# Projecting q, k and v from x itself, with 1/rms applied afterwards, in a hybrid attention, pooling and MoE block

## The chip, the cores and the metric

The kernel runs on one core of one Trainium2 chip. Its time is that of one execution on the device, in microseconds (us). TensorE does matrix products and writes to PSUM (8 banks of 128 x 512 float32 here), VectorE, ScalarE and GpSimd do elementwise work, and SyncE issues most of the DMAs. Everything computed is float32; an operand called fp32r below is a float32 tile in the form that a faster matrix product takes.

## The reference

One decoder layer on x of 256 tokens by 1024 channels (`norm1_g` and so on are gains):

```python
h = rmsnorm(x, norm1_g)                      # x * rsqrt(mean(x*x) + EPS) * g, per token
u, q, k, v, g_pool, g_attn = split(h @ w_in) # 512, 512, 512, 512, 1024, 1024 columns
q = rmsnorm(q per head of 64, q_norm_g); k = rmsnorm(k per head of 64, k_norm_g)
pool_out = pool_mixer(u) @ w_pool_up         # trailing means over 2, 4, 8, 16 tokens
attn_out = stick_breaking_attention(q, k, v) @ w_attn_up
x = x + (sigmoid(g_pool) * pool_out + sigmoid(g_attn) * attn_out) @ w_out
x = x + moe(rmsnorm(x, norm2_g))             # top 4 of 32 experts, 12 MB of weights each
```

Since 1/rms is one number for each token, h @ w is the same as (x * g) @ w with each token's row multiplied by its 1/rms afterwards. The head norm of q divides by the rms of q itself, so there a token's 1/rms cancels, but for EPS: with q' the projection without 1/rms, and r the token's mean square plus EPS, the head norm is q' * rsqrt(mean(q'*q') + EPS * r).

## The kernel before, in words

The five engines run written-out programs of their own, each strictly in order, and are tied by semaphores (`wait_ge` on one side, `then_inc` on the other). There is no planner: what is late is decided by where an instruction stands in its engine's program.

**Precision.** A matrix product of float32 is made from three faster ones. Each operand is split: ScalarE rounds it (`w_hi`, `act_in[:, 0]`), VectorE subtracts that from the original and keeps the remainder (`w_lo`, `act_in[:, 1]`); `mm3` (L1117) multiplies hi by hi, hi by lo and lo by hi. So each block of weights needs a DMA, a ScalarE copy (L545) and a VectorE subtraction (L702 to L734, shown as L704) before TensorE can use it.

**Weights.** The combined projection comes in blocks of 1024 x 512, 2 MB each, in the order q, k, v, u, gp0, gp1, pool_up, ga0, ga1, attn_up, out0, out1 (block numbers 0 to 11). `load_block` (L305) brings each in two halves of 256 columns, 1 KB for each row and partition; five raw buffers and two rounded ones are used in turn, and `used(b, h)` (L260) tells which semaphore frees them. `pieces(b)` (L278) tells in how many parts a block is split: four for block 0 and two for the others.

**The start.** SyncE loads the two tiles of x (128 tokens each, 512 KB), the gains as rows, block 0 and then the rest. ScalarE squares x with a running sum (L534), VectorE turns the sums into means (L719), GpSimd raises them to the power -0.5 (L470), VectorE scales x (`xn`, L722), TensorE transposes it in 16 pieces into banks 0 to 3 (L1113), and ScalarE and VectorE evacuate it with the gain of the channel, now one per partition, into the two parts of `act_in` (L556, L740). The evacuations stand between the four pieces of block 0 in both programs, then block 1 follows. After its one power GpSimd writes the constants (masks, identities, -1 triangles, iotas; L472 to L488), waits for the transposes, zeroes `kz` (L491), and waits for q's and k's head sums, for a power of 16 columns each (L495).

**q, k, v.** `project` (L1137) runs the three in turn, 96 matmuls of 256 columns each: the first 256 output columns over all k for both token tiles, then the other 256 for tile 0 and tile 1. ScalarE squares the result of q and k (L565), VectorE sums by head (L752), makes the means, waits for GpSimd's power and multiplies (`qn`, `kn`, L757); after q's multiplication it splits block 2. TensorE transposes `qn` after k's projection and `kn` between the two halves of v's (L1180, L1181). VectorE evacuates these with their gains: two instructions for q (L765), then half of block 3, then four for k (`kz`, L775), then the other half. ScalarE copies v out (L569). TensorE waits for all six q/k pieces and both of v (L1184, L1185) before the units.

**The units and what follows.** Some 20 units (u, gates, pool, attention heads between them) take 120 us, TensorE nearly always busy; the gates read `act_in`. Then come w_out, the second norm, the router and the experts, which stream their weights until the end.

Of the kernel before, what the change touches and what calls it, by code (L numbers as in the profile page):

```python
# [5 lines left out]
P = 128  # L6
# [18 lines left out]
def hybrid_block_kernel(nc, x, norm1_g, w_in, q_norm_g, k_norm_g, w_pool_grp, pool_scale, w_pool_up,  # L25
# [28 lines left out]
    with ExitStack() as ctx:  # L54
# [61 lines left out]
        mix_in = nc.alloc_sbuf_tensor_at("mix_in", [P, 2, 2, PAIRS, S], F32R, offset=ring_at + PR_AT * BW * 4)  # L116
        act_in = nc.alloc_sbuf_tensor_at("act_in", [P, 2, KD, S], F32R, offset=scratch_at)
# [5 lines left out]
        out_sb = gate_ring[:, 4:8, FH:2 * FH]  # L123
        act_f = act_in[:].rearrange("p a k n -> p a (k n)").bitcast(F32)
        hT = carve(scratch, 0, KD, S)
        kz = carve(scratch, 4096, HEADS, S)
        xn = carve(scratch, 4096, T, D)
# [3 lines left out]
        spos = carve(scratch, 6912, 2, 384)  # L131
        stage_down = carve(scratch, 6144, D)[0:E]
# [65 lines left out]
        s_small, s_rw = sem("small_loaded"), sem("gains_loaded")  # L198
        s_bias = sem("biases_loaded")
# [10 lines left out]
        s_xn, s_xT, s_hTh, s_hT = sem("xn_ready"), sem("x_transposed"), sem("hT_hi"), sem("hT_ready")  # L210
# [49 lines left out]
        def used(b, h):  # L260

            if BLOCKS[b] in ("q", "k", "v"):
                return (s_first, b + 1) if h == 0 else (s_proj, 2 * b + 2)
            if BLOCKS[b] in ("out0", "out1"):
                return (s_first, b - 6) if h == 0 else (s_wo, 2 * b - 18)
# [11 lines left out]

        def pieces(b):  # L278

            n = 4 if b == 0 else 2  # L280
            before = 0 if b == 0 else 4 + 2 * (b - 1)
            return [(i * BW // n, BW // n, before + i + 1) for i in range(n)]
# [18 lines left out]
        def _(sp):  # L301
# [141 lines left out]
        def _(pool):  # L443
# [46 lines left out]
            pool.wait_ge(s_xT, 1)  # L490
            nc.gpsimd.memset(kz, 0.0).then_inc(s_kz0, 1)  # L491
            pool.wait_ge(s_kz0, 1)
            for n in range(2):
# [3 lines left out]
                pool.wait_ge(s_rstd, 2 + n)  # L497
            pool.wait_ge(s_mean, 4)
# [27 lines left out]
        def _(act):  # L526
            for r, src in ((ROW_Q, q_norm_g), (ROW_K, k_norm_g)):
                for half in range(2):
                    act.dma_start(rows[r:r + 1, half * HD:(half + 1) * HD], src).then_inc(s_rw, 16)


            for t in range(T):
                act.wait_ge(s_x[t], 16)
# [1048 lines left out]
```

## Time and profile before

| | us |
|---|---|
| three runs | 1101.73, 1103.54, 1104.43 (median 1103.54) |
| the profiled execution | 1101.13 |
| its span, first to last instruction | 1099.4 |
| TensorE busy in the span | 1006.6 (92%) |
| VectorE, ScalarE, GpSimd busy | 271.5, 170.3, 19.3 |
| moved by DMA | 431.09 MB, 392 GB/s |
| mean granted TensorE clock | 0.995 of 2.4 GHz |

The profile has five kinds of view that are used below. The chain of waits follows the end of the execution back: at each moment it names what the rest was waiting for. A timeline lists an engine's instructions in order of time and merges those that follow each other; in brackets stands how long the engine had been idle and what released it. A grouping by line gives count, total and mean. A list of waits says who waited for whom. A table by windows gives the busy time of every engine and the granted clock in each stretch. Durations in a timeline that holds several instructions run from the first's start to the last's end, so with pipelining their share is less than the duration of one.

### The profile page before, as it was taken

What the parts mean: (1) busy time and instruction counts of PE and PEld (TensorE: products, weight loads), DVE (VectorE), ACT (ScalarE), POOL (GpSimd) and SP (SyncE); (2) the same over time, 40 slices, a digit from 0 to 9 for tenths busy, and PEclk for the clock granted to TensorE, in tenths of its full rate; (3) what the DMA queues carried; (4) which work ended last, traced back from release to release, by engine and by line L of the source; (5) the groups of instructions that cost most, each with busy time, mean ns of one, the idle gap of its engine ahead of it and who ended that gap; (6) DMA issues with size and microseconds to landing.
All of it is one profiled execution on the core that took longest, in us unless ns stands there. A gap on an engine that the chain in (4) does not pass through costs nothing.

```text
span 1099.4 us, 14001 instructions
## 1 busy us (share of the span) xinstructions
PE 1006.6 (92%) x5709; PEld 481.7 (44%) x5709; DVE 271.5 (25%) x475; ACT 170.3 (15%) x244; POOL 19.3 (2%) x37
## 2 busy tenths in 40 slices
PE   6999998999999999999998898888888888888997
PEld 6989997333333333333333333333333233333332
DVE  5656786211111111111111111111111101111111
ACT  5477434110000000000000000000000000000001
POOL 3200001000000000000000000000000000000000
PEclk9999998999999999999999999999999999999999
DMA  9944669999999999999999999999999999999997
GB/s 316 330 128 133 233 238 374 429 423 424 425 429 426 427 426 422 426 425 427 427 427 428 427 424 427 427 425 426 427 426 426 424 426 427 426 429 426 426 425 296
DMA packets 63048, 431.09 MB, mean 392 GB/s; under 512 B 6364, under 2 KB 27376, under 8 KB 30224
## 3 DMA queue, kind: packets, MB, share of 16 engines
q1 hardware_dynamic: 63016, 430.75, 95.1%
q8 instruction: 17, 0.28, 0.1%
q14 instruction: 7, 0.06, 0.0%
q10 hardware_dynamic: 8, 0.00, 0.0%
HBM read 429.69 MB, written 1.05 MB: 392 GB/s over the span
## 4 chain that ended last, share of the span: by engine, by line
PE 49%; DMA 40%; DVE 5%; SPq 3%; issue 2%; ACT 1%; DVEq 0%
PE bank L1104 47%; DMA gate_ring<-in_w_gate_up_dram 36%; DMA down_ring<-in_w_down_dram 4%; SPq L350 2%; DVE area_x L1032 1%; PE bank L1430 1%; DVE area_x L704 1%; DVE area_x L1016 1%; DVE area_x L1017 1%; DMA raw<-in_w_in_dram 1%; SPq L414 0%; DVE area_m L704 0%; SPq L424 0%; DVE w_lo L704 0%; DVE area_x L1020 0%
## 5 line engine op out<-in xcount | busy, mean ns | idle before, releaser
L1104 PE MATMUL bank<-gate_ring,area_m 128*64 128x512 f32 x2048 | 458.9, 596 | 44.6 <-DMA gate_ring<-in_w_gate_up_dram 44.4
L1104 PEld LDWEIGHTS bank<-gate_ring,area_m 128*64 128x64 f32 x2048 | 145.3, 137 | 335.4 <-issue 258.9
L1104 PE MATMUL bank<-down_ring,area_x 128*64 128x512 f32 x1008 | 225.2, 596 | 17.4 <-DVE area_x L1032 12.2
L1016 DVE TENSOR_SCALAR area_x<-bank 128x512 f32<-128x512 f32 x28 | 19.4, 691 | 640.7 <-PE bank L1104 640.7
L1104 PEld LDWEIGHTS bank<-down_ring,area_x 128*64 128x64 f32 x1008 | 70.0, 137 | 153.7 <-issue 130.7
L1104 PE MATMUL bank<-area_m 128*128 128x128 bf16 (+5 forms) x976 | 116.2, 281 | 1.8 <-DVE area_m L704 1.1
L1104 PEld LDWEIGHTS bank<-area_m 128*128 128x128 bf16 (+4 forms) x976 | 73.5, 115 | 54.3 <-issue 49.9
L644 ACT ACTIVATE area_x<-area_x 128x512 f32<-128x512 f32 x28 | 17.6, 630 | 435.5 <-DVE area_x L1016 435.5
L652 ACT ACTIVATE area_m<-bank 64x512 f32<-64x512 f32 x56 | 33.1, 591 | 264.8 <-PE bank L1104 264.4
L1104 PE MATMUL bank<-w_hi,act_in 128*128 128x256 f32 x320 | 58.7, 284 | 1.5 <-DVE act_in L740 1.5
L1104 PE MATMUL bank<-act_in,w_hi 128*128 128x256 f32 x320 | 58.4, 284 | 0.0
L704 DVE TENSOR_TENSOR w_lo<-raw,w_hi 128x2048 fp32r<-128x2048 f32 (+1 forms) x26 | 54.5, 2122 | 7.0 <-ACT w_hi L545 6.9
L1104 PEld LDWEIGHTS bank<-w_hi,act_in 128*128 128x128 f32 x320 | 50.2, 192 | 1.9 <-DVE act_in L740 1.9
L1104 PEld LDWEIGHTS bank<-act_in,w_hi 128*128 128x128 f32 x320 | 49.8, 192 | 0.2 <-DVE area_m L835 0.2
L545 ACT ACTIVATE w_hi<-raw 128x2048 fp32r<-128x2048 f32 (+1 forms) x26 | 45.2, 1777 | 8.2 <-DMA raw<-in_w_in_dram 4.7
L1104 PE MATMUL bank<-act_in,w_lo 128*128 128x256 f32 x160 | 45.3, 283 | 0.0
L1104 PE MATMUL bank<-w_lo,act_in 128*128 128x256 f32 x160 | 45.3, 283 | 0.0
L1104 PEld LDWEIGHTS bank<-w_lo,act_in 128*128 128x128 f32 x160 | 30.7, 192 | 0.0
L1104 PEld LDWEIGHTS bank<-act_in,w_lo 128*128 128x128 f32 x160 | 30.7, 192 | 0.0
L1430 PE MATMUL bank<-ident,area_x 128*128 128x128 f32 x112 | 19.0, 292 | 8.7 <-DVE area_x L704 8.7
L1032 DVE COPY area_x<-bank 128x512 f32<-128x512 f32 x28 | 19.3, 691 | 26.3 <-PE bank L1430 26.3
L704 DVE TENSOR_TENSOR area_m<-bank,pair_gain 128x512 f32<-128x512 f32 x32 | 21.9, 683 | 5.2 <-PE bank L1104 5.2
(193 smaller groups left out, 472.1 us busy)
## 6 DMA issues: line engine op xcount, KB each, us to landing
gate_ring<-in_w_gate_up_dram SPq DMA_DIRECT2D x128, 2048.0 KB, 27.2
down_ring<-in_w_down_dram SPq DMA_DIRECT2D x126, 1024.0 KB, 21.3
raw<-in_w_in_dram SPq DMA_DIRECT2D x16, 1024.0 KB, 11.0
raw<-in_w_out_dram SPq DMA_DIRECT2D x4, 1024.0 KB, 5.6
raw<-in_w_pool_up_dram SPq DMA_DIRECT2D x2, 1024.0 KB, 11.7
raw<-in_w_attn_up_dram SPq DMA_DIRECT2D x2, 1024.0 KB, 5.1
early_down<-in_w_down_dram SPq DMA_DIRECT2D x2, 1024.0 KB, 9.4
area_x<-in_x_dram SPq DMA_DIRECT2D x2, 512.0 KB, 3.6
```

Source lines behind the costliest of these rows:

```text
L350: sp.dma_start(dst, w_gate_up[0, bass.ds(e, 1), 2 * c * P:2 * (c + 1) * P, :] .rearrange("a (p j) n -> p (a j n)", j=2)).then_inc(done, 16)
L545: nc.scalar.activation(w_hi[b % NHI][:, lo:lo + n], raw[b % NRAW][:, lo:lo + n], ACT.Copy) \
L644: nc.scalar.activation(sig, glu, ACT.Sigmoid, scale=ALPHA).then_inc(s_sig, 1)
L652: last = nc.scalar.activation(y_pair[half * SLOTS:(half + 1) * SLOTS, c * FH:(c + 1) * FH], y_b[c * SLOTS:(c + 1) * SLOTS, :], ACT.Copy)
L704: return nc.vector.tensor_tensor(o, a, b, op)
L1016: nc.vector.tensor_scalar(glu, glu_b[:], LIMIT, None, ALU.min).then_inc(s_glu, 1)
L1017: nc.vector.tensor_scalar(lin, lin_b[:], LIMIT, -LIMIT, ALU.min, ALU.max).then_inc(s_sr, 1)
L1032: nc.vector.tensor_copy(actT, t_b[:].rearrange("p (a n) -> p a n", n=P)).then_inc(s_actT, 1)
L1104: return nc.tensor.matmul(o, lhsT, rhs, start=start, stop=True, skip_group_check=True)
L1430: last = nc.tensor.transpose(t_b[:, c * P:(c + 1) * P], lin[:, lo + c % 2:lo + 2 * P:2], ident[:])
```

## The change

x is transposed as it lands, without 1/rms, and evacuated with norm1's gains into a tile `act_raw` that q, k and v are projected from. Block 0 comes in five pieces by rows of the weights (k = 0, 1, 2-3, 4-5, 6-7, all 512 columns), each with a semaphore, and q is projected k by k. The squares of x stand on ScalarE after the second and third piece, the mean on VectorE after the fourth; GpSimd's power and its constants keep their order. v gets 1/rms in its evacuation, q and k through the EPS of their head norms. For the gates a tile with 1/rms is made beside: GpSimd adds the two parts of `act_raw` (4 instructions of 128 x 512), VectorE puts 1/rms on a diagonal, TensorE spreads it over the partitions with a matmul, VectorE copies it with its sign turned, GpSimd multiplies (4 instructions) after q's power, ScalarE rounds (4) after k's squares and VectorE subtracts (4) between the first half of block 3 and `kz`. The loads of gains go to ScalarE's queue.

```diff
+        act_raw = nc.alloc_sbuf_tensor_at("act_raw", [P, 2, KD, S], F32R, offset=ring_at + PR_AT * BW * 4)
+        normed = nc.alloc_sbuf_tensor_at("normed", [P, KD * S], F32, offset=scratch_at + KD * S * 4)
...
+        FIRST_CHUNKS = [slice(0, 1), slice(1, 2)] + [slice(k, k + 2) for k in range(2, KD, 2)]
...
@@ SyncE @@
-            for r, src in ((ROW_G1, norm1_g), (ROW_G2, norm2_g), (ROW_PS, pool_scale)):
-                n = src.shape[1] // P
-                sp.dma_start(rows[r:r + n, :], src[0].rearrange("(k p) -> k p", p=P)).then_inc(s_rw, 16)
-            load_block(0)
+            for c, ks in enumerate(FIRST_CHUNKS):
+                sp.dma_start(raw[0][:, ks.start * BLK:ks.stop * BLK].rearrange("p (k n) -> p k n", n=BLK),
+                             w_in_b[col_of["q"]][:, ks, :]).then_inc(s_block0[c], 16)
@@ GpSimd @@
-            pool.wait_ge(s_xT, 1)
             nc.gpsimd.memset(kz, 0.0).then_inc(s_kz0, 1)
             pool.wait_ge(s_kz0, 1)
-            for n in range(2):
+            pool.wait_ge(s_hT, KD)
+            for c in range(KD // 2):
+                v = slice(2 * c * S, 2 * (c + 1) * S)
+                nc.gpsimd.tensor_tensor(normed[:, v], raw_f[:, 0, v], raw_f[:, 1, v], ALU.add).then_inc(s_norm_a, 1)
+
+            def head_norms(n):
                 pool.wait_ge(s_mean, 2 + n)
                 power(tiny[:, 16 + 16 * n:32 + 16 * n], tiny[:, 16 + 16 * n:32 + 16 * n], 2 * HEADS) \
                     .then_inc(s_rstd, 1)
                 pool.wait_ge(s_rstd, 2 + n)
+
+            head_norms(0)
+            pool.wait_ge(s_spreadv, 1)
+            for c in range(KD // 2):
+                v = normed[:, 2 * c * S:2 * (c + 1) * S].rearrange("p (a n) -> p a n", n=S)
+                pool.wait_ge(s_norm_a, c + 1)
+                nc.gpsimd.tensor_tensor(v, v, rstd_rows.unsqueeze(1).to_broadcast([P, 2, S]), ALU.mult) \
+                    .then_inc(s_norm, 1)
+            head_norms(1)
@@ ScalarE @@
-            for t in range(T):
-                act.wait_ge(s_x[t], 16)
-                last = nc.scalar.activation(hT.rearrange("p a b -> p (a b)")[:, t * D:(t + 1) * D], x_sb[:, t],
-                                            ACT.Square, accum_out=tiny[:, t:t + 1])
-            last.then_inc(s_sumsq, 1)
...
+            for n in range(len(FIRST_CHUNKS)):
+                split(0, slice(n, n + 1))
+                for k in range(KD)[FIRST_CHUNKS[n]]:
...
+                    nc.scalar.activation(act_raw[:, 0, k, :], bank[k // 2][:, (k % 2) * S:(k % 2 + 1) * S], ACT.Copy,
+                                         scale=cols[:, ROW_G1 + k:ROW_G1 + k + 1]).then_inc(s_hTh, 1)
+                if 1 <= n <= T:
+                    t = n - 1
+                    act.wait_ge(s_x[t], 16)
+                    nc.scalar.activation(kz.rearrange("p a b -> p (a b)")[:, t * D:(t + 1) * D], x_sb[:, t],
+                                         ACT.Square, accum_out=tiny[:, t:t + 1]).then_inc(s_sumsq, 1)
             split(1)
...
+                if n == 1:
+                    for c in range(KD // 2):
+                        v = slice(2 * c * S, 2 * (c + 1) * S)
+                        act.wait_ge(s_norm, c + 1)
+                        nc.scalar.activation(act_in[:, 0, 2 * c:2 * c + 2, :].rearrange("p a n -> p (a n)"),
+                                             normed[:, v], ACT.Copy).then_inc(s_norm_hi, 1)
                 split(2 + n)
@@ VectorE @@
+            for n in range(len(FIRST_CHUNKS)):
+                split(0, slice(n, n + 1))
+                for k in range(KD)[FIRST_CHUNKS[n]]:
+                    dve.wait_ge(s_hTh, k // 2 * 2 + 2)
+                    nc.vector.scalar_tensor_tensor(out=act_raw[:, 1, k, :],
...
+                if n == 1 + T:
+                    dve.wait_ge(s_sumsq, T)
+                    mean(0, (tiny[:, 2:4], tiny[:, 0:2]), D)
             split(1)
+            dve.wait_ge(s_mean, 1)
+            link(nc.vector.tensor_scalar(tiny[:, 8:10], tiny[:, 2:4], EPS, None, ALU.mult))
+            dve.wait_ge(s_rstd, 1)
+            for t in range(T):
+                last = nc.vector.tensor_scalar(rstd_diag[:, t * P:(t + 1) * P], ident[:], tiny[:, 4 + t:5 + t], None,
+                                               ALU.mult)
+            last.then_inc(s_diag, 1)
...
+                if n == 0:
+                    dve.wait_ge(s_spread, 1)
+                    nc.vector.tensor_copy(cols[:, KD:NROWS], bank[1][:, S + KD:S + NROWS]).then_inc(s_cols2, 1)
+                    nc.vector.tensor_scalar(rstd_rows, bank[1][:, 0:S], -1.0, None, ALU.mult).then_inc(s_spreadv, 1)
...
             split(3, ONE)
+            for c in range(KD // 2):
+                v = slice(2 * c * S, 2 * (c + 1) * S)
+                dve.wait_ge(s_norm_hi, c + 1)
+                tt(act_in[:, 1, 2 * c:2 * c + 2, :].rearrange("p a n -> p (a n)"), normed[:, v], act_f[:, 0, v],
+                   ALU.subtract).then_inc(s_norm_lo, 1)
@@ TensorE @@
+            project_first(bank[PROJ[0]:PROJ[0] + T])
+            pe.wait_ge(s_diag, 1)
+            pe.wait_ge(s_const, 5)
+            pe.wait_ge(s_rw, 16 * 4)
+            mm(bank[1][:, 0:S], minus, rstd_diag, True)
+            nc.tensor.transpose(bank[1][:, S:S + NROWS], rows[0:NROWS], ident[0:NROWS, 0:NROWS]).then_inc(s_spread, 1)
+            project(1, bank[PROJ[1]:PROJ[1] + T], no_wait, s_proj, source=raws)
...
+            pe.wait_ge(s_norm_lo, KD // 2)
             pe.wait_ge(s_const, 7)
             pe.wait_ge(s_qk, 6)
```

## Rows read from the trace of the kernel before

**Rows 1.** Chain of waits: start us, us, what the end was waiting for.
```profile
14.35 23.30 PE bank L1104 x192
37.64 0.87 PE bank L1173 x8
...
50.92 0.60 ACT area_m L569
...
51.66 120.39 PE bank L1104 x960
```

**Rows 2.** Waits of the DMA queue: total us, times, longest us.
```profile
SPq L424 <- PE bank L1104: 436.1, 86, 30.7
```

**Rows 3.** Timeline of ScalarE to 52 us: start, us, instruction [idle before <- releaser].
```profile
3.98 1.06 ACT L534 ACTIVATE down_ring<-area_x 128x1024 f32<-128x1024 f32 x1 [0.53 <-DMA area_x<-in_x_dram]
...
5.30 1.06 ACT L534 ACTIVATE down_ring<-area_x 128x1024 f32<-128x1024 f32 x1 [0.17 <-DMA area_x<-in_x_dram]
...
10.37 2.01 ACT L545 ACTIVATE w_hi<-raw 128x1024 fp32r<-128x1024 f32 x2 [3.92 <-DMA raw<-in_w_in_dram]
12.92 1.56 ACT L556 ACTIVATE act_in<-bank,cols 128x256 fp32r<-128x256 f32 x4 [0.55 <-issue]
...
20.40 1.92 ACT L545 ACTIVATE w_hi<-raw 128x2048 fp32r<-128x2048 f32 x1 [0.76 <-DMA raw<-in_w_in_dram]
```

**Rows 4.** Timeline of TensorE, the transposes of x.
```profile
9.15 3.68 PE L1113 MATMUL bank<-ident,down_ring 128*128 128x128 f32 x16 [2.92 <-DVE down_ring L722]
```

**Rows 5.** DMA rate in 40 slices of 1.5 us, 0 to 60 us.
```profile
GB/s 0 257 394 234 272 363 360 338 332 345 349 347 348 349 348 347 349 343 351 347 350 343 347 348 187 133 252 384 312 337 401 399 388 373 351 337 356 199 25 11
```

**Rows 6.** Timeline of VectorE, to 51 us and at 183 us.
```profile
11.53 1.23 DVE L704 TENSOR_TENSOR w_lo<-raw,w_hi 128x1024 fp32r<-128x1024 f32 x1 [2.34 <-ACT w_hi L545]
...
13.82 1.65 DVE L740 SCALAR_TENSOR_TENSOR act_in<-bank,cols,act_in 128x256 fp32r<-128x256 f32 x4
...
22.35 2.29 DVE L704 TENSOR_TENSOR w_lo<-raw,w_hi 128x2048 fp32r<-128x2048 f32 x1 [0.38 <-ACT w_hi L545]
...
26.86 0.69 DVE L752 TENSOR_REDUCE tiny<-down_ring 128x8 f32<-128x512 f32 x1 [1.62 <-ACT down_ring L565]
...
30.86 1.29 DVE L704 TENSOR_TENSOR area_m<-bank,tiny 128x512 f32<-128x512 f32 x2 [3.10 <-POOL tiny L464]
...
43.55 1.40 DVE L765 TENSOR_SCALAR area_m<-bank,cols 128x512 f32<-128x512 f32 x2
...
47.07 3.09 DVE L775 TENSOR_SCALAR down_ring<-bank,cols 64x512 f32<-64x512 f32 x4
...
183.24 0.65 DVE L704 TENSOR_TENSOR area_m<-area_m 128x16 f32<-128x16 f32 x1
```

**Rows 7.** Timeline of GpSimd (POOL), to 31 us and at 183 us.
```profile
6.88 0.71 POOL L464 TENSOR_TENSOR tiny<-tiny 128x2 f32<-128x2 f32 x1 [5.22 <-DVE tiny L707]
...
12.06 0.76 POOL L460 TENSOR_SCALAR_AFFINE_SELECT item_sel<-item_sel 32x32 bf16<-32x32 bf16 x1
...
14.11 0.20 POOL L460 TENSOR_SCALAR_AFFINE_SELECT item_sel<-item_sel 32x32 bf16<-32x32 bf16 x1
...
14.61 1.82 POOL L491 MEMSET down_ring<- 128x2048 f32 x1
27.90 2.92 POOL L464 TENSOR_TENSOR tiny<-tiny 128x16 f32<-128x16 f32 x1 [11.47 <-DVE tiny L707]
...
183.19 0.66 POOL L518 TENSOR_TENSOR area_m<-down_ring,area_m 128x256 bf16<-128x256 f32 x1
```

**Rows 8.** VectorE by line and shape: count, busy us, mean ns.
```profile
L704 DVE TENSOR_TENSOR act_in<-area_m,act_in 128x512 fp32r<-128x512 f32 x4 | 2.8, 693 | 2.8 <-ACT act_in L615 2.8
...
L704 DVE TENSOR_TENSOR area_m<-area_m 128x16 f32<-128x16 f32 x10 | 2.2, 219 | 0.1
```

**Rows 9.** Windows: PE, PEld, DVE, ACT, POOL busy, granted clock, DMA share, GB/s.
```profile
182.00:184.00 2.00, 0.26 (x3) 0.16 (x3) 1.97 (x6) 1.72 (x3) 1.85 (x3) 0.50 1.05 451
...
186.00:187.00 1.00, 1.00 (x12) 1.00 (x10) 0.08 (x1) 0.18 (x1) 0.00 (x0) 0.50 0.92 393
```

More of the change, by code:

```diff
@@ L276, in hybrid_block_kernel @@
                  14: (9, BOTH), 15: (10, ONE)}
+        FIRST_CHUNKS = [slice(0, 1), slice(1, 2)] + [slice(k, k + 2) for k in range(2, KD, 2)]
         def pieces(b):
-            n = 4 if b == 0 else 2
-            before = 0 if b == 0 else 4 + 2 * (b - 1)
-            return [(i * BW // n, BW // n, before + i + 1) for i in range(n)]
+            if b == 0:
+                return [(ks.start * BLK, (ks.stop - ks.start) * BLK, i + 1) for i, ks in enumerate(FIRST_CHUNKS)]
+            before = len(FIRST_CHUNKS) + 2 * (b - 1)
+            return [(i * HW, HW, before + i + 1) for i in range(2)]
         def unit_wait(eng, n):
@@ L716, in _ @@
             link(nc.vector.memset(tiny[:, 7:8], 0.0))
-            dve.wait_ge(s_sumsq, 1)
-            mean(0, (tiny[:, 2:4], tiny[:, 0:2]), D)
-            dve.wait_ge(s_rstd, 1)
-            for t in range(T):
-                nc.vector.tensor_scalar(xn[:, t], x_sb[:, t], tiny[:, 4 + t:5 + t], None, ALU.mult) \
-                    .then_inc(s_xn, 1)
             dve.wait_ge(s_rows, 1)
-            nc.vector.tensor_copy(cols[:, 0:NROWS], bank[4][:, 0:NROWS]).then_inc(s_cols, 1)
+            nc.vector.tensor_copy(cols[:, 0:KD], bank[4][:, 0:KD]).then_inc(s_cols, 1)
             dve.wait_ge(s_cols, 1)
@@ L1107, in _ @@
             pe.wait_ge(s_const, 1)
-            pe.wait_ge(s_rw, 16 * 7)
-            nc.tensor.transpose(bank[4][:, 0:NROWS], rows[0:NROWS], ident[0:NROWS, 0:NROWS]).then_inc(s_rows, 1)
-            pe.wait_ge(s_xn, T)
-            for k in range(KD):
-                for t in range(T):
-                    last = nc.tensor.transpose(bank[k // 2][:, (k % 2) * S + t * P:(k % 2) * S + (t + 1) * P],
-                                               xn[:, t, k * P:(k + 1) * P], ident[:])
-            last.then_inc(s_xT, 1)
+            for t in range(T):
+                pe.wait_ge(s_x[t], 16)
+                for k in range(KD):
+                    last = nc.tensor.transpose(bank[k // 2][:, (k % 2) * S + t * P:(k % 2) * S + (t + 1) * P],
+                                               x_sb[:, t, k * P:(k + 1) * P], ident[:])
+                    if t == T - 1 and k % 2:
+                        last.then_inc(s_xT, 1)
+                if t == 0:
+                    pe.wait_ge(s_g1, 16)
+                    nc.tensor.transpose(bank[4][:, 0:KD], rows[0:KD], ident[0:KD, 0:KD]).then_inc(s_rows, 1)
             def mm3(o, stat, mov, start):
@@ L1135, in _, with raws, project_first, project @@
             HB = BLK // 2
-            def project(b, banks, ready, done, between=None):
+            def raws(k, cols_at, n):
+                return act_raw[:, 0, k, cols_at:cols_at + n], act_raw[:, 1, k, cols_at:cols_at + n]
+            def project_first(banks):
+                for k in range(KD):
+                    pe.wait_ge(s_hT, k + 1)
+                    if k < 2 or k % 2 == 0:
+                        pe.wait_ge(s_lo, k + 1 if k < 2 else k // 2 + 2)
+                    for t in range(T):
+                        for h in range(2):
+                            last = mm3(banks[t][:, h * HB:(h + 1) * HB], raws(k, t * P, P), weights(0, h, k * HB, HB),
+                                       k == 0 and h == 0)
+                        if k == KD - 1:
+                            last.then_inc(s_proj, 1)
+            def project(b, banks, ready, done, between=None, source=acts):
                 for t, k in [(t, k) for k in range(KD) for t in range(T)]:
```

96 lines of the change are left out of this document (50 added, 46 removed).

## The prediction

> **What bounds the kernel now.** I read the page's slices first, then the chain of waits, then each engine's timeline up to 52 us. The chain [rows 1] shows what matters for this change: TensorE starts projecting at 14.35 us, waits for nothing during q and k (192 matmuls in 23.30 us, 0.121 us each), goes on through v, waits 0.75 us for v's evacuation, and from 51.66 us is dense for 120 us. So the prologue is worth what it moves the restart at 51.66. What follows is paced by TensorE: the longest waits of the DMA queue are for expert matmuls [rows 2], and the loads of the stage between are released by units of TensorE too. I pass every microsecond of that restart on to the end, one for one.
>
> **1. The front: q starts earlier.** x lands at 3.98 and 5.30 [rows 3]. The 16 transposes took 3.68 us [rows 4]; now eight run from 3.98 and eight after the gains' transpose, and the first bank is complete at about 6.65. The five pieces of block 0 are issued from 1.70 instead of 2.77, in 2 KB rows. The DMA moves about 348 GB/s in this stretch and about 400 at its end, where 2 KB rows are on their way [rows 5]. At 390 the first piece lands about 6.4 (x's 1.05 MB by 5.30, 0.26 MB more, and some delay), bounds 5.9 and 7.2; the later pieces land before ScalarE gets to them. ScalarE's durations [rows 3]: 128x1024 copy 1.0, 128x512 copy 0.55 to 0.60, each of four evacuations 0.39, a square with its read-out 1.15. In program order: piece 0 to 6.95, k=0 7.45, piece 1 8.0, k=1 8.45, square 9.6, piece 2 10.65, k=2,3 11.45, square 12.6, piece 3 13.65, k=4,5 14.45, piece 4 15.5, k=6,7 16.25, the halves of block 1 to 18.2 and 20.05. (Block 1's second half was waited for until 20.40 [rows 3]; it now lands about 1 us earlier for the issue and 1 for the faster pieces.)
> VectorE: the remainders of the pieces cost 1.2 for 1024 columns and about half for 512, those of x 0.41 [rows 6]. The one for k=0 waits for two evacuations, so to 8.9; piece 1 and k=1 to 9.9; k=2,3 12.7; k=4,5 15.7; **the mean of x's squares only then, 15.85** (it was at 6.56, just ahead of GpSimd's power [rows 7]); k=6,7 17.9; k's halves at 2.29 each to 20.5 and 22.8. TensorE starts q at 8.95, 5.4 us earlier, waits a little in between and ends at 21.1 (k=6 ready 17.5, before it k=5 ends 18.2, then 24 matmuls). It then waits for the diagonal, which VectorE makes after both halves: 23.35. With the spreading matmul and one transpose (0.35) **k starts at 23.75**, against 25.9 before (96 matmuls after 14.35). Of 5.4 us 2.1 are left, and k ends at 35.3 (was 37.64).
>
> **2. The GpSimd chain is what is late next.** Its program is in order: power for 1/rms, the constants, kz's memset, now four adds, then the power for q's heads. Before, that first power ran at 6.88, and constants and memset lasted from 7.59 to 16.43 [rows 7]: 8.84 us that nobody waited for. Now the power ends at 16.6, and the 8.84 us come after it.
> Beside what? A 32x32 select that takes 0.20 alone took 0.76 while VectorE ran a remainder with both inputs in SBUF, and ended with it (12.82 against 12.76) [rows 6, 7]. At 183 us the reverse: a 128x16 VectorE operation, 0.22 in the mean [rows 8], took 0.65 and ended at 183.89, GpSimd's at 183.85 [rows 6, 7]. So the two engines take turns when both read SBUF like this. Now two selects meet k's two remainders: about 2.3 and 1.1 us of waiting, where before the selects from 12.06 to 14.11 lost about 1.5 (2.05 less two of 0.20 and their gaps) [rows 7]. That is up to 1.9 more; with a part of it beside other gaps I take 10.0 for 8.84: adds from 26.6.
> A GpSimd add of 128x512 isn't in the trace. Nearest is 128x256 with two inputs, 0.66 [rows 7]: 0.66 if size cost nothing, 1.69 as twice the longest of its group. I take 1.23, near twice 0.66 less a fixed part. Four: 4.9, to 31.5. Then q's power, 2.92 [rows 7], to 34.45 (before it ended at 30.82), VectorE's two multiplications 1.29 [rows 6], to **35.8**. TensorE wants q at 35.3 and gets it 0.5 late; its transposes (0.87 [rows 1]) end at 36.7.
> The Trainium skill (SBUF — State Buffer, section on SBUF's two separate sides) says the pair of ports that VectorE and GpSimd share is an exclusive lock for a whole instruction, for VectorE operations with two SBUF inputs against GpSimd ones that read SBUF. The two pairs of rows agree; by it the sum stays, and without it the third rival holds.
> The skill's GPSIMD Engine Reference, section on engine selection, advises VectorE for elementwise work, GpSimd being about twice as slow; its 4497 ns for a 2048-column addition give an estimate of some 1.1 to 1.2 us for 512. By that figure the sum would be at most 0.8 lower.
>
> **3. Block 2, k's heads, and the four multiplications.** They start at 34.45 on GpSimd, 1.23 each by the same bounds, and VectorE's split of block 2 (2 x 2.29) stands behind q's multiplications. Taking turns: second multiplication to 36.95, first half to 39.2, third to 40.4, second half to 42.65, fourth to 43.9. TensorE needs v's first half from 36.7 and **waits 2.5 us**, to 39.25; its half ends at 45.0. k's squares are ready at 36, but their sums stand behind block 2: two reductions at 0.69, and 0.35 from the last one's end to the power [rows 6, 7], to 44.35; power 2.9, to 47.25; k's heads to **48.55** (was 43.6). TensorE **waits 3.6 us**, transposes to 49.5, v's second half to 55.2.
>
> **4. The tail on VectorE.** From k's heads to kz's last piece were 6.6 us, 43.55 to 50.16 [rows 6], and TensorE restarted 1.5 us after. Now four subtractions for the gates stand in it, 0.69 each [rows 8], a little less back to back: 2.5. 48.55 + 6.6 + 2.5 = **57.7**. TensorE waits for six q/k pieces as well as the new tile, and is done with v at 55.2 + 0.75 = 55.95, so it restarts at 57.7. Against 51.66: **6.1 us later**.
> Costing nothing: the row loads on ScalarE's queue (one issue more; it waits for x anyway), the later release of block 2's slot (ScalarE comes to it after q's squares), the scale in v's evacuation (same instruction), the small copy of the other gains (inside the wait for q's power; without it 0.5), ScalarE's four rounded copies (2.4 us, behind the last multiplication at 43.9; with block 3's copies, 3.7, they end at 48.4, where VectorE wants the first at 49.95). With GpSimd out of the way these would still leave the tail of step 4.
>
> **Sum.** The profiled execution took 1101.13 us (span 1099.4 and 1.7 around it); plus 6.1 is 1107.2. The median before is 2.41 above that execution, so 1103.54 + 6.1 = **1109.6**. With 0.66 or 1.69 per GpSimd operation (six on the path) it is 3.4 less or 2.8 more: 1106.2 to 1112.4 is the forecast's own range.
>
> **The rivals.**
> *A, GpSimd hides beside k (not slower).* The front's 2.1 us stay, q's power ends in time, block 2's split meets no one. Then k's heads come 6.1 after k's end at 35.3, the tail adds 6.6 + 2.5: 50.55, 1.1 us earlier, **1102.4**. It is decided at q's power: it has to end by about 30.8. For it: GpSimd sat idle for 11.47 us ahead of q's power [rows 7]. Against it: mean at 15.85, and 8.84 us of constants stand between. The most it could give, with the tail hidden too, is 2.3.
> *B, GpSimd's two-input operations are slow.* At 1.69 each: +8.9, **1112.4**. For it: the group's longest, 0.845 for half the columns; against it: that one met VectorE, the shortest is 0.66.
> *C, no taking turns.* Constants 1.15 less, block 2 2.35 less: +2.6, **1106.1**. Against it the two pairs of rows.
> *D, the clock.* TensorE has three waits over 2 us. In 182 to 184 us of the trace TensorE was busy for 0.26 of 2 us and its granted clock was 0.50, that is 1.2 GHz; in 186 to 187, with dense matmuls again, it was still 0.50 [rows 9]. Inside the prologue a slow stretch hides behind VectorE (v would end at up to 56.7, under 57.7); if 57.7 itself starts at the low level, some 2.5 us at half pace cost 1.3: **1110.9**. The trace for it: the last two waits, 3.6 and 2.5 us. Against it: after the transposes' end at 12.83 TensorE stood for 1.5 us and q's matmuls still came at 0.121 [rows 1, 4].
> *E, it does not do what it says in front:* the first piece lands late (7.2 instead of 6.4). Everything moves by 0.8: 1110.4, inside the forecast's range.
>
> **How the numbers follow.** Forecast with E 0.52, A 0.16, B 0.12, C 0.12, D 0.08. 0.3% of this kernel is 3.3 us, about what its measurement can tell from none. A is within it, except a tail of 0.05 for more than 3.3 saved; C is split, 0.08 of it within; of the forecast 0.04 lies within. Faster 0.05, same 0.11 + 0.08 + 0.04 = 0.23, slower 0.72. Range 1103.2 to 1113.5: it takes in B and C and leaves out most of A.
>
> **What would show it.** q's first matmul near 9 and k's near 23.8; GpSimd's power for 1/rms at 15.9, its adds from about 26.6 at 1.2 each; q's power ending at 34 to 35; VectorE's remainders of block 2 longer than 2.29 or apart from each other, beside GpSimd's multiplications; TensorE waiting before v's first half and before k's transposes, and restarting near 57.7 on kz's last piece. The prediction is wrong if q's power ends near 31, or if the dense stretch starts before 52.

## The result, and the profile after

The changed kernel takes **1110.69 us** in the median of five runs (1109.73 to 1111.04) where the kernel before takes 1103.54, now in five runs too (1101.73 to 1104.43): a ratio of 1.0065, interval 1.0053 to 1.0076, or 7.15 us more. 1109.6 was forecast. The profiled execution took 1111.04 us, 9.9 more than the one before, which was 2.4 us under its kernel's median.

The page of the kernel after, its first lines (busy us, share of the span, instructions):

```profile
span 1109.2 us, 14041 instructions
...
PE 1013.0 (91%) x5712; PEld 486.5 (44%) x5712; DVE 276.2 (25%) x485; ACT 173.0 (16%) x249; POOL 35.9 (3%) x45
```

GpSimd is busy for 3% of the span, and yet it is the reason. The chain of waits of the kernel after (start us, us, what the end was waiting for), in the part that [rows 1] show of before:

```profile
16.03 1.55 POOL tiny L477
...
18.69 1.90 POOL area_m L473
...
20.91 2.33 POOL area_m L473
...
28.10 1.37 POOL normed L509 x2
...
30.59 2.55 POOL normed L509 x2
33.15 2.89 POOL tiny L477
...
37.41 1.18 DVE w_lo L744
...
39.53 3.38 DVE w_lo L744
...
44.26 1.23 DVE tiny L799 x2
45.56 2.90 POOL tiny L477
...
49.83 1.97 PE bank L1240 x8
51.80 7.31 PE bank L1160 x48
...
59.14 0.69 ACT area_m L607
...
59.97 120.37 PE bank L1160 x960
```

Before, the chain ran through TensorE alone from 14.35 on [rows 1]. Now it runs through GpSimd from 16.03 to 36.04, through VectorE's split of block 2, through GpSimd again, and only then through TensorE. The dense stretch starts at 59.97 against 51.66: **8.3 us later**, 6.1 were forecast. It lasts as long as before, 120.4 us. At 193.08 the chain is still 8.3 behind (before: 184.79). From there on the distance moves with TensorE's granted clock. From 194.3 to 198.3 us the kernel after ran at 0.50, and at 204.74 it is 9.6 behind (before: 195.16). From 207.8 to 210.0 the kernel before ran at 0.54, and at 226.05 (before: 218.17) 7.9 are left. In the expert stretch they are 9.3 at 274.19 (before: 264.93) and 9.8 at the end.

GpSimd's timeline of the kernel after (start, us, instruction, in brackets its idle time before and who ended it), beside [rows 7]:

```profile
16.03 1.54 POOL L477 TENSOR_TENSOR tiny<-tiny 128x2 f32<-128x2 f32 x1 [14.37 <-DVE tiny L747]
...
28.10 5.05 POOL L509 TENSOR_TENSOR normed<-act_raw 128x512 f32<-128x512 f32 x4
...
36.10 9.22 POOL L522 TENSOR_TENSOR normed<-normed,down_ring 128x512 f32<-128x512 f32 x4
```

And VectorE's, beside [rows 6]:

```profile
17.99 2.43 DVE L744 TENSOR_TENSOR w_lo<-raw,w_hi 128x2048 fp32r<-128x2048 f32 x1 [0.21 <-ACT w_hi L572]
20.79 2.29 DVE L744 TENSOR_TENSOR w_lo<-raw,w_hi 128x2048 fp32r<-128x2048 f32 x1 [0.37 <-ACT w_hi L572]
...
23.29 0.55 DVE L786 TENSOR_SCALAR down_ring<-ident,tiny 128x128 f32<-128x128 f32 x2
...
36.13 1.29 DVE L744 TENSOR_TENSOR area_m<-bank,tiny 128x512 f32<-128x512 f32 x2 [10.24 <-POOL tiny L477]
37.33 5.58 DVE L744 TENSOR_TENSOR w_lo<-raw,w_hi 128x2048 fp32r<-128x2048 f32 x2
...
53.21 2.49 DVE L744 TENSOR_TENSOR act_in<-normed,act_in 128x512 fp32r<-128x512 f32 x4
```

The four additions cost 1.26 each where no one is beside them, the multiplications 2.3 each beside block 2's split, which itself takes 5.58 where it took 4.48 before. VectorE stood idle for 10.24 us ahead of q's multiplications. Both selects on the chain, 1.9 and 2.3 us (0.29 for the one at 17.99), end 0.16 us after VectorE's remainders of block 1 do. The two small scalings of k's sums on VectorE (44.26) take 1.22 us instead of 0.36 (in a2, where GpSimd does nothing then) and end 0.16 after the last multiplication.

Last the clock, in windows of the kernel after (window, its length, busy us and instructions of PE, PEld, DVE, ACT, POOL, granted clock, DMA share, GB/s):

```profile
24.00:26.00 2.00, 2.00 (x9) 1.62 (x10) 1.82 (x6) 1.51 (x1) 1.29 (x8) 0.62 1.10 349
...
46.00:48.00 2.00, 0.00 (x0) 0.00 (x0) 0.00 (x0) 2.00 (x2) 2.00 (x1) 1.00 1.05 385
50.00:52.00 2.00, 2.00 (x10) 2.00 (x11) 2.00 (x3) 0.00 (x0) 0.00 (x0) 0.50 1.08 359
54.00:56.00 2.00, 2.00 (x14) 2.00 (x14) 2.00 (x4) 0.00 (x0) 0.00 (x0) 0.70 0.05 18
```

TensorE waited 2.3 us for the diagonal, and the first matmuls of k came at a granted clock of 0.62; it waited 4.1 us for k's heads, and the transposes (1.97 us instead of 0.87) and the first part of v's second half (7.31 instead of 5.76) ran at 0.50, the 1.2 GHz level. From 56 us on the clock was back at 1.00.

### The profile page after: what moved, and what is told of

Its sections match the earlier page's. It is cut to its first block, busy times and chain, and to the rows that moved or that the text cites. A ratio compares the mean times of both kernels' runs of the same rounds, so it can differ in the third digit from the quotient of the medians.

```text
span 1109.2 us, 14041 instructions
## 1 busy us (share of the span) xinstructions
PE 1013.0 (91%) x5712; PEld 486.5 (44%) x5712; DVE 276.2 (25%) x485; ACT 173.0 (16%) x249; POOL 35.9 (3%) x45
## 4 chain that ended last, share of the span: by engine, by line
PE 46%; DMA 39%; DVE 5%; SPq 3%; issue 3%; POOL 2%; ACT 1%; POOLq 0%; DVEq 0%
PE bank L1160 44%; DMA gate_ring<-in_w_gate_up_dram 35%; DMA down_ring<-in_w_down_dram 4%; SPq L363 2%; DVE area_x L1088 1%; PE bank L1504 1%; DVE area_x L1072 1%; DVE area_x L744 1%; DVE area_x L1073 1%; POOL tiny L477 1%; DVE area_m L744 1%; DVE w_lo L744 1%; POOL area_m L473 0%; SPq L427 0%; POOL normed L509 0%
## 5 line engine op out<-in xcount | busy, mean ns | idle before, releaser
L744 DVE TENSOR_TENSOR w_lo<-raw,w_hi 128x2048 fp32r<-128x2048 f32 (+2 forms) x27 | 56.0, 2094 | 7.0 <-ACT w_hi L572 6.9
L572 ACT ACTIVATE w_hi<-raw 128x2048 fp32r<-128x2048 f32 (+2 forms) x27 | 45.7, 1717 | 9.2 <-DMA raw<-in_w_in_dram 5.6
L1160 PE MATMUL bank<-w_hi,act_raw 128*128 128x256 f32 x192 | 38.7, 300 | 2.6 <-DVE act_raw L773 1.7
L1160 PEld LDWEIGHTS bank<-w_hi,act_raw 128*128 128x128 f32 x192 | 32.7, 207 | 3.3 <-DVE act_raw L773 2.1
L1160 PE MATMUL bank<-w_lo,act_raw 128*128 128x256 f32 x96 | 28.5, 297 | 0.0
L1160 PE MATMUL bank<-w_hi,act_in 128*128 128x256 f32 x128 | 23.4, 284 | 0.0
```

The costliest lines, as they stand in the source:

```text
L572: nc.scalar.activation(w_hi[b % NHI][:, lo:lo + n], raw[b % NRAW][:, lo:lo + n], ACT.Copy) \
L744: return nc.vector.tensor_tensor(o, a, b, op)
L1160: return nc.tensor.matmul(o, lhsT, rhs, start=start, stop=True, skip_group_check=True)
```

## Experiments

All start from the changed kernel unless said otherwise; a ratio is to the kernel before, run again beside each group (medians 1103.5 to 1103.7). "Restart" is the start of the dense stretch in the profiled execution, "k's heads" the end of VectorE's two multiplications that finish `kn`.

### First four: order, tile, clock, split

**a1_consts_first.** In GpSimd's program:

```diff
-            pool.wait_ge(s_mean, 1)
-            power(tiny[:, 4:6], tiny[:, 2:4], T)
-            pool.wait_ge(s_rstd, 1)
             link(nc.gpsimd.memset(mask_bf, 0.0))
             ...                                  # the other constants
+            pool.wait_ge(s_mean, 1)
+            power(tiny[:, 4:6], tiny[:, 2:4], T)
+            pool.wait_ge(s_rstd, 1)
```

> GpSimd writes its constants before it waits for x's mean; all else as in the changed kernel (restart of the dense stretch at 59.97 us, 1110.7 us). Theory (GpSimd's chain is late because 8.8 us of constants now stand behind the mean, and the locks stretch it): adds start near 18.5 instead of 28.1, but meet the two remainders of block 1; q's power ends near 31 instead of 36.0, k's heads are ready near 45, restart at 53.5 to 56, time about 1105 (1103.5 to 1107). Rival (the front's smaller gain and VectorE's longer tail cost the time, GpSimd hides): restart within 1 us of 59.97, time 1110 to 1111.

Measured: 1108.32 us, ratio 1.0043 (1.0030 to 1.0056); restart 57.57, k's heads 48.38. Better than the change by 2.4 us, but the gain expected was missed. GpSimd's timeline of this kernel, then VectorE's:

```profile
19.21 7.63 POOL L509 TENSOR_TENSOR normed<-act_raw 128x512 f32<-128x512 f32 x4
```

```profile
20.50 2.76 DVE L744 TENSOR_TENSOR w_lo<-raw,w_hi 128x2048 fp32r<-128x2048 f32 x1 [0.54 <-ACT w_hi L572]
23.19 1.23 DVE L783 TENSOR_SCALAR tiny<-tiny 128x2 f32<-128x2 f32 x1
24.45 2.47 DVE L786 TENSOR_SCALAR down_ring<-ident,tiny 128x128 f32<-128x128 f32 x2
```

The additions, nine microseconds earlier, now meet block 1's second remainder, and then the scalings that k's start hangs on: two of 128x128 took 2.47 instead of 0.55. The diagonal came late, TensorE waited 4.4 us, k started at 28.43 and took 13.85 us, at first at a clock of 0.50. The GpSimd chain was shortened and the wait moved to VectorE.

**a2_no_tile.** GpSimd's eight operations are left out; ScalarE copies and VectorE subtracts from raw x, so the work beside them stays:

```diff
-  nc.gpsimd.tensor_tensor(normed[:, v], raw_f[:, 0, v], raw_f[:, 1, v], ALU.add)
-  nc.gpsimd.tensor_tensor(v, v, rstd_rows..., ALU.mult)
-  act.wait_ge(s_norm, c + 1)
-  nc.scalar.activation(act_in[:, 0, ...], normed[:, v], ACT.Copy)
+  nc.scalar.activation(act_in[:, 0, ...], raw_f[:, 0, v], ACT.Copy)
```

> GpSimd's four additions and four multiplications are left out, so the gates read x times gains without 1/rms; ScalarE's four copies and VectorE's four subtractions stay, and the constants stay behind the mean. Theory: q's power 28.1 to 31.0, k's heads near 44.5, the tail with the four subtractions ends near 53.5, restart 53.6, time about 1104.4. Rival (the tail and the front do it): over 1108.

Measured: 1103.55 us, ratio 1.0002 (0.9993 to 1.0010). The chain of waits of this kernel:

```profile
27.58 2.93 POOL tiny L477
...
41.70 0.68 DVE area_m L733
...
51.56 122.03 PE bank L1149 x960
```

The eight operations are worth 7.1 us of 1110.7 here, the whole of the change's loss (6.3 was expected). q's power ends at 30.5 (36.0 in the changed kernel) and k's heads at 42.38 (49.78). The restart came 2 us earlier than expected (I had k's heads near 44.5), and the dense stretch took 1.6 us more than [rows 1]: after a wait of 2.3 us its first 2 us stood at a granted clock of 0.50, the next at 0.71.

**a3_kept_busy.** Matmuls whose results nobody reads fill two of TensorE's waits:

```diff
+            for _ in range(18):
+                mm(bank[1][:, 0:S], act_raw[:, 0, 0, 0:P], act_raw[:, 0, 1, :], True)
             pe.wait_ge(s_diag, 1)
+            # and 34 into bank[6] ahead of k's transposes
```

> TensorE does 18 matmuls of 256 columns into a free bank while it waits for the diagonal, and 34 while it waits for k's heads; nothing else changes. If the low clock after the wait of 4.1 us is what made TensorE and not VectorE's tail the last (rival D, wrongly hidden in the prediction): v's second half takes 5.8 instead of 7.3 us, TensorE waits for the last piece of kz, restart 58.8, time 1109.5. k's projection ends near 36.3 instead of 37.9, and that moves nothing by itself. If the clock has no part: restart 60.0 or a little later.

Measured: 1110.53 us, 1.0067 (1.0054 to 1.0080); restart 58.89. From 50 to 56 us the granted clock is 1.00 with 19 to 20 matmuls in each 2 us, and TensorE now waits at the end for VectorE (its longest waits, total us, times, longest):

```profile
PE bank L1160 <- DVE down_ring L831: 2.3, 1, 2.3
```

That is kz's last piece, the end that was forecast. So the low clock was worth 1.1 us of the restart, and its removal can't be told in the median (1109.5 was expected).

**a4_split2_first.** In VectorE's program for q's heads (n == 0):

```diff
+                if n == 0:
+                    split(2)
                 dve.wait_ge(s_rstd, 2 + n)
                 ...
-                    split(2)
```

> VectorE splits block 2 before it waits for q's power (it stood idle for 10.2 us there) instead of after it. Theory with the lock: the second half meets the additions, which end about 2.3 us later, q's heads near 39.6 instead of 37.4, but the multiplications run free (5 us instead of 9.2) and k's sums stand behind nothing: k's heads near 47.6, restart near 56.8, time about 1107.5. Rival without turns between the engines: additions and multiplications as long as before, k's heads near 45, restart near 54.5, time about 1105.2.

Measured: 1109.05 us, 1.0052 (1.0039 to 1.0065), 1.5 more than expected; restart 56.23 and k's heads 47.05, each 0.6 earlier. GpSimd's timeline of this kernel, then VectorE's:

```profile
27.65 7.10 POOL L509 TENSOR_TENSOR normed<-act_raw 128x512 f32<-128x512 f32 x4
...
37.71 5.02 POOL L522 TENSOR_TENSOR normed<-normed,down_ring 128x512 f32<-128x512 f32 x4
```

```profile
25.51 5.59 DVE L744 TENSOR_TENSOR w_lo<-raw,w_hi 128x2048 fp32r<-128x2048 f32 x2
```

The multiplications that took 9.22 beside the split take 5.02 without it; the additions, now beside it, 7.10 instead of 5.05. The turns move with the neighbour, as the prediction had it. The scalings of k's sums, now beside the multiplications, took 2.45 us instead of 0.36.

### Second four: what shares the turns, and whether a better order exists

**b1_write_only.** The multiplications are replaced by GpSimd memsets of nearly their length, which read nothing:

```diff
-  nc.gpsimd.tensor_tensor(v, v, rstd_rows..., ALU.mult).then_inc(s_norm, 1)
+  nc.gpsimd.memset(early_down[...][:, 0:1400], 0.0).then_inc(s_norm, 1)
```

> In place of GpSimd's four multiplications stand four memsets of 1400 columns (1.25 us each by the 1.81 us for 2048), which read no SBUF; the gates lack 1/rms. Theory that the two engines take turns where both read two operands: the memsets take 5.1 us in all instead of 9.2 beside VectorE's split of block 2, the split 4.5 instead of 5.6, k's heads are ready near 47.9 instead of 49.8, restart 55.5 to 58 (by the clock), time 1107.5 to 1110. Rival, that GpSimd's work beside VectorE is slow whatever it does: 9 us again for the four, restart 60.

Measured: 1106.69 us, 1.0035 (1.0021 to 1.0048); restart 57.05 and k's heads 47.76, both as expected, the time 0.8 under its range. GpSimd's timeline, then VectorE's:

```profile
36.01 5.42 POOL L523 MEMSET early_down<- 128x1400 f32 x4
```

```profile
37.26 4.48 DVE L744 TENSOR_TENSOR w_lo<-raw,w_hi 128x2048 fp32r<-128x2048 f32 x2
```

The subtractions at full pace and the memsets close to it (5.1 expected), side by side for 4.2 us. These two-input subtractions take turns with GpSimd where it reads SBUF, not wherever the two work at once. The Trainium skill (SBUF — State Buffer, on SBUF's two separate sides) limits its lock in the same way, for VectorE operations with two SBUF inputs, to GpSimd operations that read; the run agrees: 5.42 against 9.22. For VectorE operations with one tensor input that cannot be said: c1's trace below has a meeting that speaks against it.

**b2_squares_first.** The squares of x stand on ScalarE ahead of the first piece of the weights, and `mean(0, ...)` on VectorE right behind x, instead of after the third piece.

> ScalarE squares x before the first piece of block 0 (it stood idle from 4.7 to 7.2 us), VectorE takes the mean at once; the tile and the rest as in the changed kernel. Theory: power for 1/rms near 7.9 and constants behind it hidden again; the pieces are split 2.1 us earlier; the additions start near 16 and meet the remainders of block 1, which they push back as in the run with the constants first; k starts near 24, k's heads near 43.5, restart 52 to 55, time 1104 to 1106. Rival (only the clock and the tail matter): restart no earlier than in the run with the constants first, 57.6.

Measured: 1106.9 us, 1.0033 (1.0022 to 1.0045); restart 55.98. The power ran at 7.60, and GpSimd, then VectorE, met again as in a1:

```profile
17.08 9.19 POOL L509 TENSOR_TENSOR normed<-act_raw 128x512 f32<-128x512 f32 x4
```

```profile
25.10 1.45 DVE L784 TENSOR_SCALAR down_ring<-ident,tiny 128x128 f32<-128x128 f32 x2
```

k started at 27.47, where 24 was expected, and restart and time missed their ranges by 1.0 and 0.9.

**b3_all_moves.** The tile is kept. Together: b2, a1, a4, the diagonal made before block 1's remainders, and the four subtractions for the gates moved into VectorE's wait for k's power.

> Squares and mean first, constants ahead, diagonal before block 1, block 2 split ahead of q's heads, the gates' four subtractions in the wait for k's power; the tile is still made on GpSimd. Theory: k starts at q's end near 21, k ends near 32.5, k's heads near 39, restart 46.6 to 49, time 1098.5 to 1101. If the locks cost more than hidden, restart near 51 and the time of the kernel before.

Measured: **1100.22 us**, 0.9971 (0.9962 to 0.9980); restart 49.41, 0.4 outside its range; the time is inside. The chain of waits:

```profile
23.25 11.73 PE bank L1158 x96
...
49.41 120.37 PE bank L1158 x960
```

With five moves in the order of three engines' programs (GpSimd, ScalarE, VectorE), and all its operations, the changed kernel is 10.5 us faster than as it was, and 3.3 faster than the one before. k starts at 23.25 and not near 21: TensorE worked from 9.30 on without a wait, but q's first matmuls came at about half the pace (11 from 10 to 12 us, 19 in 2 us from 14 on).

**b4_in_evacuation.** No tile: the gates and u are projected from raw x too, and 1/rms is multiplied in where VectorE evacuates them; squares, mean and diagonal early.

```diff
-  nc.vector.tensor_copy(gate_p[:, k:k + 2, :], both)
+  tt(gate_p[:, k:k + 2, :], both, rstd_rows.unsqueeze(1).to_broadcast([P, 2, S]), ALU.mult)
```

> No tile at all: u and the gates are projected from x times gains too, and VectorE multiplies 1/rms in while it evacuates them (a copy from PSUM becomes a multiplication; the four attention gates get one more, in VectorE's idle time); squares, mean and diagonal first. Theory: k starts near 21, restart near 46.5 on v's evacuation, time 1098.5 (1097 to 1100). Rival: the attention gates' evacuation stands behind VectorE's splits and slows the units: restart the same, but the dense stretch longer than 120.4 us.

Measured: 1102.22 us, 0.9985 (0.9976 to 0.9993), against 1098.5; restart 49.94 against 46.5. That misses the expectation twice, in front as b3 does and in the units, where its rival came true. Its chain leaves TensorE after 696 matmuls:

```profile
49.94 88.70 PE bank L1139 x696
...
140.51 2.29 DVE area_m L724
```

The split of the gates' bias holds VectorE when an evacuation is due that was ScalarE's before; the way from restart to the second transposes is 123.8 us instead of 121.3.

### Last four: the tile on the old kernel, and the best order

**d1_tile_on_before.** The kernel *before*, with eight GpSimd operations of the same shapes and the same two places in its program, whose results nobody reads.

> The kernel before, with GpSimd's eight operations of 128x512 alone added where the change has them (four additions behind kz's memset, four multiplications behind q's power; the result goes to an unused place). Theory (the eight hurt because constants and mean are late and VectorE's split of block 2 meets them): additions 18.2 to 25 beside block 1's remainders, whose ends move by up to 2.4 us but TensorE wants them at 25.9 only; q's power ends at 30.8 as before; multiplications beside the split of block 2, which takes 5.6 instead of 4.5; k's power starts at 40 instead of 39.4; restart 51.7 to 52.7, time 1103.5 to 1105. Rival (eight GpSimd operations cost some 7 us wherever they stand, as leaving them out gave back): time near 1110.

Measured: 1103.89 us, 1.0004 (0.9995 to 1.0013). GpSimd's timeline and the chain of waits:

```profile
18.85 9.99 POOL L498 TENSOR_TENSOR early_down<-act_in 128x512 f32<-128x512 f32 x4 [1.89 <-DVE act_in L752]
...
32.85 9.14 POOL L508 TENSOR_TENSOR early_down<-early_down,act_in 128x512 f32<-128x512 f32 x4
```

```profile
14.87 24.80 PE bank L1116 x192
...
54.00 120.38 PE bank L1116 x960
```

The operations take 19.1 us, more than in the changed kernel (14.3), and cost nothing that can be measured, where the same eight cost 7.1 there. So it is not their length but what stands ahead of them and behind them. In its profiled execution the restart was 2.3 later than [rows 1], which was not expected: 0.5 of it because q started later (x landed 0.2 later), 1.5 because q and k's 192 matmuls took 24.80 instead of 23.30, and 0.3 where the chain now leaves TensorE for k's power: the transposes of `kn` start at 46.38, 0.1 after v's first half ends, and take 1.09 instead of 0.87. The 1.5 is clock:

```profile
16.00:18.00 2.00, 2.00 (x11) 2.00 (x11) 2.00 (x4) 1.82 (x4) 0.96 (x1) 0.50 1.10 349
```

In the same window of the kernel before 19 matmuls started at a clock of 1.00. TensorE had stood for 2.1 us ahead of q here and for 1.5 there. Why the clock fell in this execution stays open, and with it how much of the 2.3 a typical one has: the profiled execution of the kernel before was 2.4 us under its median, this one is at its own.

**c1_bias_late.** b4, with the first half of the bias's split moved off VectorE's place at the 16th unit to behind the units, and TensorE waiting only for the scaled copy of a gate, not for its sigmoid.

> The version with 1/rms in the evacuations, with the first half of the gate-up biases' split moved behind the units, and TensorE waiting for the scaling and no longer for the sigmoid before it reuses a bank. If VectorE's order was what stretched the units there: the way from the restart to the second transposes is 121.3 instead of 123.8 us, restart 49.9, time about 1100. If not, it stays at 1102.

Measured: 1100.76 us, 0.9967 (0.9955 to 0.9979); restart 49.20, and 121.7 us to the second transposes (170.91): b4's loss of 2.5 us is gone but for 0.4. At 16 us its trace shows something else. VectorE's second scaling for the diagonal meets a GpSimd memset (GpSimd's timeline, then VectorE's):

```profile
16.25 1.87 POOL L501 MEMSET down_ring<- 128x2048 f32 x1
```

```profile
16.29 1.92 DVE L764 TENSOR_SCALAR down_ring<-ident,tiny 128x128 f32<-128x128 f32 x1
```

The scaling ends with the memset (18.21 and 18.12), where two of them took 0.48 in b4, with no memset beside them. The two-input remainder behind it stands in the trace from 17.44 on, before the scaling's end, at its usual 2.29. So in this one meeting a scaling with one tensor input lasted as long as a GpSimd operation that only writes.

**c2_bias_late_warm and c3_all_moves_warm.** c1 and b3, each with matmuls on the identity ahead of q:

```diff
+            for _ in range(8):
+                mm(bank[5][:, 0:P], ident[:], ident[:], True)
```

> The same, with eight 128x128 float32 matmuls into a free bank between the transposes of x and q. The first matmuls of q came every 0.21 us until 12.8; if that is the clock after the gap of 2 us, they now come at 0.12, q, k and v move 1.5 us ahead and the restart with them, to 48.4, time about 1098.7. If the low pace has another cause, nothing moves.

> All moves (tile on GpSimd), with the same eight matmuls. q and k move ahead up to 1.5 us, but GpSimd's multiplications end at 36.8 whatever TensorE does, k's power follows them, so k's heads stay near 41.5 and the restart moves by 0.3 to 0.8 us only, to about 48.9, time 1099.8. If TensorE alone were the bound there: restart 47.9, time 1098.7.

Measured: c2 **1099.04 us**, 0.9955 (0.9942 to 0.9968), the fastest of all here, restart 48.73; c3 1100.7 us, 0.9971 (0.9960 to 0.9982), restart 49.96, no gain over b3. c2 came near its expectation, c3 missed its own by 1.1 in the restart and 0.9 in the time; c2's interval overlaps those of c1 and b3. The windows from 10 to 12 us of b3, and then of c3:

```profile
10.00:12.00 2.00, 2.00 (x11) 2.00 (x11) 2.00 (x4) 2.00 (x5) 0.00 (x0) 1.00 1.10 342
```

```profile
10.00:12.00 2.00, 2.00 (x20) 2.00 (x19) 2.00 (x4) 2.00 (x4) 0.00 (x0) 1.00 1.10 344
```

The fillers give TensorE its full pace from the first matmul of q, and yet k starts only 0.5 us earlier in c2 (22.92 against 23.39) and 0.2 in c3 (23.05 against 23.25). In c3 that is lost again before k's power, in the chain of b3 and then of c3:

```profile
36.42 0.57 DVE tiny L797 x2
```

```profile
36.22 1.32 DVE tiny L797 x2
```

The small scalings of k's sums now meet a GpSimd multiplication. The power starts at 37.61 instead of 37.05, and that is the 0.55 by which the restart is later. The rest of the fillers' gain in front goes to the fillers themselves and to a later start of the splits: in c2 they occupy TensorE until q's first matmul starts at 10.56, against 9.28 in c1, though its operands were ready by 9.98 (there 9.23). Of the 1.75 us by which q takes less time, 1.28 are lost that way.

## Why the prediction was right

The mechanism was: q may start 5 us earlier, but the mean of x's squares comes 9 us later, GpSimd's constants then stand behind it and ahead of q's heads, and the two engines take turns. Step by step, forecast first:

- **The front.** q at 8.95, measured 9.63; the mean by 15.85, measured 15.88; the diagonal 23.35 and 23.84; k's start 23.75 and 24.75; k's end 35.3 and 37.9. The first piece was split at 7.18, not 6.4: that is rival E, at its upper bound. Its 0.8 did not reach the restart, since ScalarE's steps behind it were a little shorter than forecast (k=4,5 at 14.48, forecast 14.45) and the mean did not move. Of the 2.6 us at k's end 1.0 is the start and 1.5 the clock: its first matmuls at 0.62. TensorE waited for v's first half anyway, 0.9 instead of the 2.5 forecast, so this cost nothing.
- **The GpSimd chain.** Additions from 26.6 forecast, 28.10 measured. Two terms were too small: the power for 1/rms took 1.54 instead of 0.71, because it also met a remainder of VectorE's, and ended 17.57 instead of 16.6; and the selects waited for all of both remainders. From there the steps were right: 4.9 against 5.05 for four additions, q's power 2.9, q's heads 35.8 against 37.42 in VectorE's order, 1.6 late of which 1.5 came in with the additions' start.
- **The turns.** Multiplications to 43.9 forecast, 45.32 measured; block 2's second half 42.65 against 42.91; k's power from 44.35 against 45.56; k's heads 48.55 against 49.78; TensorE's wait 3.6 against 4.1. The multiplications began 1.65 late and took 9.2, 9.45 forecast; the split of block 2 took 5.6 from its start where 6.85 was forecast, since it was held for one multiplication and not for two. The 0.35 from the last sum to k's power was too small: the scalings between them took 1.22, held by the last multiplication. a4 and b1 showed the mechanism: 9.22 us of multiplications become 5.02 without the neighbour, and none of it is left when GpSimd only writes.
- **The tail.** Four subtractions 2.5 forecast, 2.49 measured; kz's last piece at 58.71, k's heads plus 8.9 against plus 9.1 forecast.
- **The step that failed** (1.1 us of the restart, inside the forecast's range) is in rival D: "Inside the prologue a slow stretch hides behind VectorE (v would end at up to 56.7, under 57.7)". v's second half ended at 59.11 and its evacuation, not kz, released TensorE at 59.97, 1.3 us behind kz. The forecast's own base for v was 1.2 low already (k's heads), and the low clock cost 2.65 (1.1 in the transposes, 1.55 in v) where 1.5 had been allowed. a3 measured what it was worth: 1.1 us of the restart.
- **The sum.** 6.1 forecast; 1.2 for the chain in front of k's heads and 1.3 for v's end behind kz (1.1 of it clock by a3; some 0.2 pass between kz and a restart there too), less 0.2 in the tail, make 8.4, and 8.3 were measured. The medians differ by 7.15, 1.2 less, and the profiled executions by 9.9, 1.6 more: the median less the restart lies between 1049.6 and 1052.8 us over the kernels here, so a single restart says the time to about 1.6 us. So it is partly luck that the median came within 1.1 of the forecast: the restart was 2.2 later than forecast, and passing it on one for one gave 1.2 too much. The granted clock around 194 and 208 us moved that distance by 1.3 and 1.7 between the two profiled executions; the rest of the scatter was not settled.

**Rivals.** A (GpSimd hides beside k) named its own condition, q's power ending by about 30.8. In a2, without the tile, it ends at 30.5, and the restart is 51.56 where A had 50.55; with the tile it ended at 36.0. B (1.69 each) falls: 1.26. C (no turns) falls by a4 and b1. D did cost, but inside the prologue and not behind the restart.

**Where my experiments' expectations failed** there were two main causes. I took turns only between two-input operations: a1 and b2 moved the additions onto the diagonal, which I had not counted as a neighbour, and c3 lost in the same way. And I had q's first matmuls at full pace in b3 and b4, where they came at half; c2 and c3 show that eight small matmuls ahead restore it, for a net 0.5 and 0.2 us. The misses of a2 (better by 0.9), of b1 (0.8 under its range), of a4 (1.5 over) and of d1's restart are explained by neither. The three moves that ran alone gave 1.6 (a4), 2.4 (a1) and 3.8 us (b2), and behind a1 and b2 stood a new wait; all five together gave 10.5. The early diagonal and the early subtractions were not run alone.

**Shown and argued.** Shown: the eight operations are the whole loss (a2); they cost it by their place (d1, b3); two-input subtractions take turns only with a GpSimd that reads (b1); the clock's share of the restart (a3). Argued only: that the selects and the power end late for the same turns (by their ends against VectorE's in the trace), and that a one-input scaling is held by a memset (one meeting, in c1). Open: the scatter behind the restart, and the clock in d1.

## What to carry to other kernels

An engine that is 3% busy can set the end: walk its program in order, and look at what a late input pushes in front of the instruction that somebody waits for; independent constants and memsets belong ahead of the first wait. Before placing a GpSimd operation, list which VectorE operations run in those microseconds, small scalings too, and ask who waits for them. When one move gains less than its sum, look for the wait that it created before giving it up: here five moves made a loss of 7 us into a gain of 3, while dropping the tile and multiplying in the evacuation gave about the same: 1100.76 (c1) against 1100.22 (b3) without fillers, 1099.04 (c2) against 1100.7 (c3) with them, with intervals that overlap.

## What was not expected of the hardware

- VectorE operations with a single tensor input take turns with GpSimd as well: a 128x2 scaling took 1.23 us instead of 0.26, two of 128x128 took 2.47 instead of 0.55 (a1), some 0.96 us more for each instruction. One of 128x128 took 1.92 us beside a memset, which reads nothing (c1, one meeting).
- A small GpSimd operation beside a long remainder ends only after it: two columns took 1.54 instead of 0.71 beside a 128x1024 remainder, a select 2.33 instead of 0.29 beside a 128x2048 one.
- At q's start the column of the granted clock reads 1.00 while 11 matmuls start in 2 us, and 20 (the last fillers among them) with eight small matmuls ahead (b3, c3). The column alone doesn't show such a stretch; the count of matmuls does.
